# Expert pairs of a top-2 mixture layer from the seventh on: h turned a pair late, scatter and down products regrouped

## The chip, the cores and the metric

One core of a Trainium2 chip runs the whole layer. The metric is the device time of one launch in microseconds, median of the runs; lower is better. The kernel before takes 473.58 us, the median of 3 runs (473.19 to 473.99).

## The reference, cut to what matters

A hybrid encoder layer of 256 tokens and 1024 channels: a mixing sub-layer (convolution branch, windowed attention, gates, output projection), LayerNorm, and then a hierarchical mixture of 32 experts with hidden width 256, top-2 within one group of 8, and a last LayerNorm. Only the expert part is touched:

```python
for e in range(N_EXPERTS):
    hg, hu = jnp.split(t @ w_gate_up[e], 2, axis=-1)
    out = out + comb[:, e:e + 1] * ((jax.nn.silu(hg) * hu) @ w_down[e])
```

`comb` holds the two routing weights of each token and zeros elsewhere; all is in float32.

## The kernel before, in words

The five engines and the DMA queue of SyncE each have their own instruction list, written in order by hand and tied together by counting semaphores. The mixing part runs first. Then tokens are sorted by expert, and the experts are worked off in 16 pairs (2p, 2p+1), with 64 token places for each expert of a pair. A pair p passes through these steps:

- `gate_up(p)` (L1638, TensorE): 8 tiles of channels x 2 experts. Each matmul fills 64 columns of the array with the tokens of one expert and streams 512 weight columns; two such matmuls, one for each expert, run side by side. Each of the 16 matmuls shows as two records, so a pair has x32 records in 16 rounds of two, and a half of the weights x16 in 8 rounds. Output is `gu_bank(p)`, bank 0.
- `swish(p)` (L824, ScalarE), then `gate_times_up(p)` (L1263, VectorE), which gives h in `h_sb`; `h_ready` counts it.
- `turn_h(p)` (L1664, TensorE): two full-width transposes of h into `turn_bank`, bank 7. `copy_hT(p)` (L830, ScalarE) copies them to `hT`.
- `down_pair(p)` (L1676, TensorE): 64-column matmuls again, x16 records in 8 rounds, the first four rounds for half `c` = 0 of the 1024 outputs and the rest for half 1, from `hT` into `y_bank[c]`. `split_y_hi(p)` (L838, ScalarE) and `split_y_lo(p)` (L1277, VectorE) split y into a high and a low part, half by half.
- `scatter(p, u, c)` (L1699, L1700, TensorE): four full-width matmuls for each half c, which add y to the rows of its tokens in the accumulating banks 3 to 6. It waits for `y_lo_done` of that half.
- `slot_info(p + 1)` (L1622, TensorE): two tiny full-width matmuls that fetch token numbers and routing weights of the next pair; `copy_info` (L813, L816, ScalarE) copies them, and `products(p + 1)`, the body of `gate_up`, waits for that copy (`info_copied`).

TensorE's order for pair p from 2 on is one line each in `pair(p)`: gate/up of p, scatter of p-1 half 0, turn of p, scatter of p-1 half 1, slot info of p+1, down of p. Pair 1 differs: in it `turn_h(0)` is called in the middle of the gate/up products, between the two halves of the weights.

SyncE loads the weights: per pair four gate/up halves and two down matrices, 1 MB each, six transfers. There are three homes for each kind, so pair p can be loaded when pair p-3 has been read. The queue is worked off in order:

```python
            def refill(p):
                for c in range(2):
                    sp.wait_ge(gu_done if c else gu_half_done, p - RING + 1)
                    for e in (2 * p, 2 * p + 1):
                        load_half(e, c)
            def refill_down(p):
                sp.wait_ge(down_done, 2 * (p - RING + 1))
                for e in (2 * p, 2 * p + 1):
                    load_down(e)
            for p in range(RING + 2, PAIRS):
                refill(p)
                refill_down(p)
```

Of the kernel before, what the change touches and what calls it, by code (L numbers as in the profile page):

```python
# [14 lines left out]
P = 128  # L15
D = 1024
SEQ = 256
# [16 lines left out]
HT = HIDDEN // P  # L34
# [58 lines left out]
PAIRS = EXPERTS // 2  # L93
# [10 lines left out]
EXTRA, GU_HOMES = SLOTS, SLOTS + 2  # L104
LATE, FIRST, WD_HOMES = SLOTS, SLOTS + 2, SLOTS + 4
RING = 3


def gu_home_of(e):

    return (e % 2, 2 + e % 2, EXTRA + e % 2)[e // 2 % RING]


def gu_loads(e):

    return e // 2 // RING + 1


def wd_home_of(e):

    if e < 2:
        return FIRST + e
    return (LATE + e % 2, e % 2, 2 + e % 2)[e // 2 % RING]


def wd_loads(e):

    return 1 if e < 2 else (e // 2 + RING - 1) // RING

# [33 lines left out]
def encoder_kernel(nc, first, x, consts, dists, chan, rows, w_in, w_attn, w_conv, w_out, ln1, ln2, w_router,  # L163
                   w_gate_up, w_down, out):
    with ExitStack() as ctx:
        def sb(name, shape, dt=F32):
            return ctx.enter_context(nc.sbuf_tensor(name, shape, dt))

        def sem(name):
            return ctx.enter_context(nc.semaphore(name))  # L170
# [36 lines left out]
        load_i = sb("load_i", [1, 1], I32)  # L207
# [66 lines left out]
        def by_row(w):  # L274
# [47 lines left out]
        y_bank, turn_bank = [bank[1], bank[2]], bank[7]  # L322
# [47 lines left out]
        gu_half_done, gu_done, swish_done, h_ready, h_turned, hT_copied = (  # L370
            sem(n) for n in ("gu_half_done", "gu_done", "swish_done", "h_ready", "h_turned", "hT_copied"))
# [8 lines left out]
        def from_pair(p, n):  # L380

            return not isinstance(p, int) or p >= n

        def is_pair(p, n):
            return isinstance(p, int) and p == n
# [9 lines left out]
        def ln1_shift(k):  # L395

            return par[:, A_LN1 + KT + k:A_LN1 + KT + k + 1]

        def info_out(p):

            if is_pair(p, 0):
                return turn_bank[:, 0:6]
            return (bank[5] if is_pair(p, 1) else bank[0])[:, 0:6]

        def gu_bank(p):

            return bank[6] if is_pair(p, 1) else bank[0]
# [36 lines left out]
        def _(sp):  # L444
# [66 lines left out]
# [11 lines that stand above are left out]
# [112 lines left out]
        def _(act):  # L634
# [185 lines left out]
            def swish(p):  # L820
                act.wait_ge(gu_done, p + 1)
                if from_pair(p, 1):
                    act.wait_ge(h_ready, p)
                nc.scalar.activation(swished, gu_bank(p)[:, 0:HIDDEN], ACT.Silu).then_inc(swish_done, 1)  # L824
# [28 lines left out]
            def pair(p, u):  # L853
                swish(p)
                copy_hT(p)
                if p < PAIRS - 1:
                    copy_info(p + 1, 1 - u)
                split_y_hi(p)
# [20 lines left out]
            copy_sorted()  # L879
            copy_info(2, 0)  # L880
            split_y_hi(1)
            for p in range(2, PAIRS):
                pair(p, p % 2)
            load = act.value_load(load_i[0:1, 0:1], min_val=0, max_val=SEQ)
            with act.If(load > WIN):
                with act.Fori(0, EXPERTS) as e:
# [20 lines left out]
        def _(dve):  # L907
# [31 lines left out]
            done = [0]  # L939
# [353 lines left out]
            def pair(p, u):  # L1293
                gate_times_up(p, u)
                build_scatter(p, u)
                if p + 2 < PAIRS:
                    build_gather(p + 2, u)
                split_y_lo(p)
# [34 lines left out]
            split_y_lo(0)  # L1333
            copy_sorted()
            split_y_lo(1)
            for p in range(2, PAIRS):
                if p == PAIRS - 1:
                    load = dve.value_load(load_i[0:1, 0:1], min_val=0, max_val=SEQ)
                pair(p, p % 2)
            with dve.If(load > WIN):  # L1340
                with dve.Fori(0, EXPERTS) as e:
                    for u in range(2):
                        n = e * 2 + (PAIRS + u)
                        build_more(e, n, u)
                        gate_times_up(n, u)
                        build_scatter(n, u)
                        split_y_lo(n)
                dve.wait_ge(scattered, PAIRS + 2 * EXPERTS)
# [24 lines left out]
        def _(pe):  # L1373
# [244 lines left out]
            def slot_info(p, u):  # L1618

                pe.wait_ge(gat_built, p + 1)  # L1620
                for t in range(TT):
                    ins = mm(info_out(p), gat[u][:, t, :], info[u][:, t, :], start=(t == 0), stop=(t == TT - 1))  # L1622
                ins.then_inc(info_done, 1)

            def products(p, u, weights):

                if from_pair(p, 2):
                    pe.wait_ge(xg_ready, p - 1)
                if from_pair(p, 2):

                    pe.wait_ge(h_ready, p)
                    pe.wait_ge(info_copied, p + 1)
                for k in range(KT):
                    if is_pair(p, 0) and k % 2 == 0:
                        pe.wait_ge(first_copied, k // 2 + 1)
                    n = slice(k % (KT // 2) * 2 * HIDDEN, (k % (KT // 2) + 1) * 2 * HIDDEN)
                    for j in range(2):
                        ins = mm(gu_bank(p)[j * WIN:(j + 1) * WIN, :], xg[u][:, k, j * WIN:(j + 1) * WIN],  # L1638
                                 weights(j, k // (KT // 2), k % (KT // 2) == 0)[:, n], start=(k == 0), stop=(k == KT - 1))
                    if k == KT // 2 - 1:  # L1640
                        ins.then_inc(gu_half_done, 1)
                        if is_pair(p, 1):
                            turn_h(0)
                ins.then_inc(gu_done, 1)

            def gate_up(p, u):

                def weights(j, c, first):
                    e = 2 * p + j
                    if first:  # L1650
                        pe.wait_ge(gu_loaded[gu_home_of(e)][c], 16 * gu_loads(e))
                    return gu_home(e, c)

                products(p, u, weights)
# [5 lines left out]
            def turn_h(p):  # L1660
                pe.wait_ge(h_ready, p + 1)
                pe.wait_ge(info_copied, 2 if is_pair(p, 0) else p + 1)
                for k in range(HT):
                    ins = nc.tensor.transpose(turn_bank[:, k * P:(k + 1) * P], h_sb[:, k * P:(k + 1) * P], ident)  # L1664
                ins.then_inc(h_turned, 1)
# [14 lines left out]
            def scatter(p, u, c):  # L1680

                if c == 0:
                    pe.wait_ge(scatter_built, p + 1)
                if is_pair(p, 0):
                    pe.wait_ge(sums_by_dve if c else sums_by_act, TT)
                whole = is_pair(p, PAIRS - 1) and c == 1
                if whole:
                    pe.wait_ge(y_hi_done, 2 * PAIRS)
                else:
                    pe.wait_ge(y_lo_done, 2 * p + (c + 1 - unsplit(p)))  # L1690
                for t in range(TT):
                    dst = out_bank[2 * t + c][:]
                    s = scatter_matrix[u][:, t * P:(t + 1) * P]
                    n = slice(c * HALF, (c + 1) * HALF)
                    if whole:
                        ins = mm(dst, s.bitcast(F32), y_last, start=False, stop=True, skip_group_check=True)
                        ins.then_inc(scattered if t == TT - 1 else last_done, 1)
                        continue
                    mm(dst, s, y_hi[:, n], start=False, stop=False, skip_group_check=True)  # L1699
                    ins = mm(dst, s, y_lo[:, n], start=False, stop=True, skip_group_check=True)  # L1700
                    if c and t == TT - 1:
                        ins.then_inc(scattered, 1)
                    elif is_pair(p, PAIRS - 1):
                        ins.then_inc(last_done, 1)

            def down_pair(p):

                for e in (2 * p, 2 * p + 1):
                    pe.wait_ge(wd_loaded[wd_home_of(e)], 16 * wd_loads(e))
                down(p, lambda j: wd_home(2 * p + j))  # L1710

            def pair(p):
                u = p % 2
                gate_up(p, u)
                scatter(p - 1, 1 - u, 0)
                turn_h(p)
                scatter(p - 1, 1 - u, 1)
                if p < PAIRS - 1:
                    slot_info(p + 1, 1 - u)
                down_pair(p)  # L1720
# [14 lines left out]
            pe.wait_ge(xgT_even, KT // 2)  # L1735
            for c in range(2):
                scatter(0, 0, c)
            for p in range(2, PAIRS):
                pair(p)
            for c in range(2):  # L1740
                scatter(PAIRS - 1, 1, c)


            load = pe.value_load(load_i[0:1, 0:1], min_val=0, max_val=SEQ)
# [77 lines left out]
```

## Time and profile before

| what | value |
|---|---|
| median of 3 runs | 473.58 us |
| the profiled execution, its own time | 473.26 us |
| its span in the trace | 471.5 us |
| TensorE busy in the span | 98% |
| VectorE, ScalarE, GpSimd busy | 52%, 44%, 47% |
| gate/up of pair 6 starts | 329.92 us |
| down of the last pair starts | 455.71 us |

The span is the stretch that the trace covers; the profiled execution took 1.76 us more than it. TensorE's busy share is an upper reading, because the ends of matmuls are modelled; the start of each is recorded, so times below are read from start to start. In a timeline row the last column, where there is one, is the idle time of the engine before it and who ended it.

### The profile page before, as it was taken

What the parts mean: (1) busy time and instruction counts of PE and PEld (TensorE: products, weight loads), DVE (VectorE), ACT (ScalarE), POOL (GpSimd) and SP (SyncE); (2) the same over time, 40 slices, a digit from 0 to 9 for tenths busy, and PEclk for the clock granted to TensorE, in tenths of its full rate; (3) what the DMA queues carried; (4) which work ended last, traced back from release to release, by engine and by line L of the source; (5) the groups of instructions that cost most, each with busy time, mean ns of one, the idle gap of its engine ahead of it and who ended that gap; (6) DMA issues with size and microseconds to landing.
All of it is one profiled execution on the core that took longest, in us unless ns stands there. A gap on an engine that the chain in (4) does not pass through costs nothing.

```text
span 471.5 us, 7554 instructions
## 1 busy us (share of the span) xinstructions
PE 463.3 (98%) x2788; PEld 323.0 (69%) x2788; DVE 244.2 (52%) x543; ACT 208.9 (44%) x467; POOL 223.2 (47%) x190
## 2 busy tenths in 40 slices
PE   8999999999999999999999999999999999999994
PEld 7999999989999999998873544444444334444431
DVE  3089899868998566356377532222222222222115
ACT  4544555478975679454683422221211122222213
POOL 3998899946866578999546121111111001111002
PEclk9999999999999999999999999999999999999997
DMA  8899989634443345899947989999999999999922
GB/s 292 291 378 360 343 301 359 198 120 140 164 133 135 136 134 177 295 358 341 340 187 281 423 325 419 422 423 420 422 420 422 421 422 420 420 420 423 423 116 91
DMA packets 27093, 145.14 MB, mean 308 GB/s; under 512 B 3120, under 2 KB 3376, under 8 KB 14512
## 3 DMA queue, kind: packets, MB, share of 16 engines
q1 hardware_dynamic: 27056, 144.65, 78.9%
q8 instruction: 23, 0.38, 0.3%
q14 instruction: 14, 0.11, 0.1%
HBM read 143.59 MB, written 1.05 MB: 307 GB/s over the span
## 4 chain that ended last, share of the span: by engine, by line
PE 94%; ACT 3%; DVE 1%; issue 1%; POOL 0%; ACTq 0%; DVEq 0%; POOLq 0%
PE bank L1638 23%; PE bank L1379 14%; PE bank L1381 13%; PE bank L1380 13%; PE bank L1676 12%; PE bank L1699 4%; PE bank L1700 3%; PE bank L1459 1%; PE bank L1437 1%; PE bank L1407 1%; PE bank L1664 1%; DVE stat L1136 1%; PE bank L1613 1%; PE bank L1612 1%; PE bank L1447 1%
## 5 line engine op out<-in xcount | busy, mean ns | idle before, releaser
L576 POOL TENSOR_TENSOR w_lo<-raw,w_hi 128x512 fp32r<-128x512 f32 x140 | 182.8, 1324 | 44.0 <-ACT w_hi L647 41.0
L647 ACT CAST w_hi<-raw 128x512 fp32r<-128x512 f32 x140 | 85.3, 620 | 77.3 <-PE bank L1381 71.2
L1379 PE MATMUL bank<-x_hi,w_hi 128*128 128x256 f32 x400 | 115.5, 289 | 0.1
L1381 PE MATMUL bank<-x_hi,w_lo 128*128 128x256 f32 x400 | 113.1, 283 | 0.0
L1380 PE MATMUL bank<-x_lo,w_hi 128*128 128x256 f32 x400 | 113.1, 283 | 0.0
L932 DVE SCALAR_TENSOR_TENSOR bank<-slots,par,bank 128x256 f32<-128x256 f32 x232 | 92.3, 480 | 0.3
L605 POOL COPY raw<-gates 128x512 f32 x28 | 19.8, 709 | 144.7 <-PE bank L1638 133.5
L1638 PE MATMUL bank<-slots,raw 128*64 128x512 f32 x352 | 77.7, 593 | 0.0
L1379 PEld LDWEIGHTS bank<-x_hi,w_hi 128*128 128x128 f32 x400 | 76.6, 192 | 0.8 <-POOL w_lo L576 0.5
L1380 PEld LDWEIGHTS bank<-x_lo,w_hi 128*128 128x128 f32 x400 | 76.7, 192 | 0.3
L1381 PEld LDWEIGHTS bank<-x_hi,w_lo 128*128 128x128 f32 x400 | 76.7, 192 | 0.0
L1638 PEld LDWEIGHTS bank<-slots,raw 128*64 128x64 f32 x352 | 25.0, 137 | 48.9 <-issue 48.7
L1263 DVE SCALAR_TENSOR_TENSOR pT<-pT,kT,bank 128x256 f32<-128x256 f32 x16 | 7.7, 480 | 87.3 <-ACT pT L824 84.0
L1277 DVE TENSOR_TENSOR w_lo<-bank,w_hi 128x512 fp32r<-128x512 f32 x31 | 21.3, 691 | 57.9 <-ACT w_hi L838 57.9
L824 ACT ACTIVATE pT<-bank 128x256 f32<-128x256 f32 x16 | 6.2, 385 | 94.0 <-PE bank L1638 94.0
L1676 PE MATMUL bank<-slots,kT 128*64 128x512 f32 x160 | 36.5, 598 | 0.0
L1638 PE MATMUL bank<-extra,raw 128*64 128x512 f32 x80 | 35.2, 593 | 0.0
L1638 PE MATMUL bank<-spare,raw 128*64 128x512 f32 x80 | 35.2, 593 | 0.0
L838 ACT CAST w_hi<-bank 128x512 fp32r<-128x512 f32 x31 | 18.1, 586 | 37.9 <-PE bank L1676 33.3
L1699 PE MATMUL bank<-w_hi,w_lo 128*128 128x512 f32 x62 | 27.3, 440 | 0.0
L1638 PEld LDWEIGHTS bank<-extra,raw 128*64 128x64 f32 x80 | 10.9, 137 | 22.6 <-issue 22.6
L1700 PE MATMUL bank<-w_lo 128*128 128x512 f32 x62 | 24.5, 396 | 0.0
(234 smaller groups left out, 653.2 us busy)
## 6 DMA issues: line engine op xcount, KB each, us to landing
slots<-in_w_gate_up SPq DMA_DIRECT2D x44, 1024.0 KB, 12.5
raw<-in_w_in SPq DMA_DIRECT2D x45, 512.0 KB, 4.3
slots<-in_w_down SPq DMA_DIRECT2D x20, 1024.0 KB, 13.2
extra<-in_w_gate_up SPq DMA_DIRECT2D x10, 1024.0 KB, 13.4
spare<-in_w_gate_up SPq DMA_DIRECT2D x10, 1024.0 KB, 15.6
late<-in_w_down SPq DMA_DIRECT2D x10, 1024.0 KB, 16.2
raw<-in_w_attn SPq DMA_DIRECT2D x8, 512.0 KB, 3.3
raw<-in_w_conv SPq DMA_DIRECT2D x8, 512.0 KB, 3.8
```

The costliest lines, as they stand in the source:

```text
L576: nc.gpsimd.tensor_tensor(w_lo[:, n % SPLIT, m], raw[:, raw_of(b), m], w_hi[:, n % SPLIT, m].bitcast(F32), ALU.subtract).then_inc(w_lo_don ...
L605: ins = nc.gpsimd.tensor_copy(xg[u][:, :, j * WIN:(j + 1) * WIN], xgT[:, :, bass.ds(at, WIN)])
L647: nc.scalar.copy(w_hi[:, n % SPLIT, m], raw[:, raw_of(b), m]).then_inc(w_hi_done, 1)
L932: ins = nc.vector.scalar_tensor_tensor(dst, h_pad[:, i, tap:tap + SEQ], w, so_far, ALU.mult, ALU.add)
L1277: nc.vector.tensor_tensor(y_lo[:, n], y_bank[c][:], y_hi[:, n].bitcast(F32), ALU.subtract).then_inc(y_lo_done, 1)
L1379: mm(dst, ah, bh, start=first, stop=False, **kw)
L1380: mm(dst, ah, bl, start=False, stop=False, **kw)
L1381: return mm(dst, al, bh, start=False, stop=last, **kw)
L1638: ins = mm(gu_bank(p)[j * WIN:(j + 1) * WIN, :], xg[u][:, k, j * WIN:(j + 1) * WIN], weights(j, k // (KT // 2), k % (KT // 2) == 0)[:, n], ...
L1676: ins = mm(y_bank[c][j * WIN:(j + 1) * WIN, :], hT[:, k, j * WIN:(j + 1) * WIN], by_row(weights(j))[:, k, n], start=(k == 0), stop=(k == H ...
L1699: mm(dst, s, y_hi[:, n], start=False, stop=False, skip_group_check=True)
L1700: ins = mm(dst, s, y_lo[:, n], start=False, stop=True, skip_group_check=True)
```

## The change

From pair 6 on (`STAGGER = 6`, the seventh pair) the order on TensorE is: gate/up of p, with the turn of h of pair p-1 between its two halves (for p over 6); the scatter of pair p-2 in one piece (of pair 5 at p = 6, none at p = 7); slot info of p+1, now into bank 7; the down products of p-1 (none at p = 6). After the loop come the turn of pair 15, the scatter of pair 14, down of pair 15 and the scatter of pair 15. ScalarE's and VectorE's lists are regrouped to match. SyncE's and GpSimd's lists are not edited.

```diff
--- before.py
+++ after.py
@@ -104,6 +104,7 @@
 EXTRA, GU_HOMES = SLOTS, SLOTS + 2
 LATE, FIRST, WD_HOMES = SLOTS, SLOTS + 2, SLOTS + 4
 RING = 3
+STAGGER = 6
 
 
 def gu_home_of(e):
@@ -396,10 +397,16 @@
 
             return par[:, A_LN1 + KT + k:A_LN1 + KT + k + 1]
 
+        def staggered(p):
+
+            return isinstance(p, int) and STAGGER < p < PAIRS
+
         def info_out(p):
 
             if is_pair(p, 0):
                 return turn_bank[:, 0:6]
+            if staggered(p):
+                return turn_bank[:, HT * P:HT * P + 6]
             return (bank[5] if is_pair(p, 1) else bank[0])[:, 0:6]
 
         def gu_bank(p):
@@ -879,8 +886,18 @@
             copy_sorted()
             copy_info(2, 0)
             split_y_hi(1)
-            for p in range(2, PAIRS):
+            for p in range(2, STAGGER):
                 pair(p, p % 2)
+            for p in range(STAGGER, PAIRS):
+                if p > STAGGER:
+                    copy_hT(p - 1)
+                swish(p)
+                if p < PAIRS - 1:
+                    copy_info(p + 1, (p + 1) % 2)
+                if p > STAGGER:
+                    split_y_hi(p - 1)
+            copy_hT(PAIRS - 1)
+            split_y_hi(PAIRS - 1)
             load = act.value_load(load_i[0:1, 0:1], min_val=0, max_val=SEQ)
             with act.If(load > WIN):
                 with act.Fori(0, EXPERTS) as e:
@@ -1333,10 +1350,17 @@
             split_y_lo(0)
             copy_sorted()
             split_y_lo(1)
-            for p in range(2, PAIRS):
-                if p == PAIRS - 1:
-                    load = dve.value_load(load_i[0:1, 0:1], min_val=0, max_val=SEQ)
+            for p in range(2, STAGGER):
                 pair(p, p % 2)
+            for p in range(STAGGER, PAIRS):
+                gate_times_up(p, p % 2)
+                build_scatter(p, p % 2)
+                if p + 2 < PAIRS:
+                    build_gather(p + 2, p % 2)
+                if p > STAGGER:
+                    split_y_lo(p - 1)
+            load = dve.value_load(load_i[0:1, 0:1], min_val=0, max_val=SEQ)
+            split_y_lo(PAIRS - 1)
             with dve.If(load > WIN):
                 with dve.Fori(0, EXPERTS) as e:
                     for u in range(2):
@@ -1641,6 +1665,8 @@
                         ins.then_inc(gu_half_done, 1)
                         if is_pair(p, 1):
                             turn_h(0)
+                        if staggered(p):
+                            turn_h(p - 1)
                 ins.then_inc(gu_done, 1)
 
             def gate_up(p, u):
@@ -1735,8 +1761,23 @@
             pe.wait_ge(xgT_even, KT // 2)
             for c in range(2):
                 scatter(0, 0, c)
-            for p in range(2, PAIRS):
+            for p in range(2, STAGGER):
                 pair(p)
+            for p in range(STAGGER, PAIRS):
+                gate_up(p, p % 2)
+                if p != STAGGER + 1:
+                    done = p - 1 if p == STAGGER else p - 2
+                    for c in range(2):
+                        scatter(done, done % 2, c)
+                if p < PAIRS - 1:
+                    pe.wait_ge(hT_copied, p)
+                    slot_info(p + 1, (p + 1) % 2)
+                if p > STAGGER:
+                    down_pair(p - 1)
+            turn_h(PAIRS - 1)
+            for c in range(2):
+                scatter(PAIRS - 2, PAIRS % 2, c)
+            down_pair(PAIRS - 1)
             for c in range(2):
                 scatter(PAIRS - 1, 1, c)
 
```

## Rows read from the trace of the kernel before

**Rows 1.** Windows: us, busy PE PEld DVE ACT POOL, granted clock, DMA share, GB/s.

```profile
291.10:304.04 12.94, 12.94 (x62) 5.25 (x60) 3.38 (x7) 2.72 (x9) 1.44 (x2) 1.00 1.01 420
...
433.43:446.37 12.94, 12.94 (x62) 5.25 (x60) 2.13 (x4) 2.72 (x9) 0.00 (x0) 1.00 1.02 423
```

**Rows 2.** Timeline of TensorE over pair 3: start, length, line, count.

```profile
291.10 7.04 PE L1638 MATMUL bank<-slots,raw 128*64 128x512 f32 x32
298.07 0.50 PE L1699 MATMUL bank<-w_hi,w_lo 128*128 128x512 f32 x1
...
299.14 0.44 PE L1664 MATMUL bank<-con,pT 128*128 128x128 f32 x2
299.33 0.48 PE L1699 MATMUL bank<-w_hi,w_lo 128*128 128x512 f32 x1
...
300.12 0.40 PE L1700 MATMUL bank<-w_lo 128*128 128x512 f32 x1
300.35 0.28 PE L1622 MATMUL bank<-info,gat 128*128 128x6 f32 x2
300.56 3.65 PE L1676 MATMUL bank<-late,kT 128*64 128x512 f32 x16
```

**Rows 3.** Timeline of TensorE over pair 1, whose gate/up has a turn inside.

```profile
253.75 3.65 PE L1638 MATMUL bank<-slots,raw 128*64 128x512 f32 x16
257.33 0.44 PE L1664 MATMUL bank<-con,pT 128*128 128x128 f32 x2
257.70 3.65 PE L1638 MATMUL bank<-slots,raw 128*64 128x512 f32 x16
261.18 3.60 PE L1676 MATMUL bank<-gates,kT 128*64 128x512 f32 x16
```

**Rows 4.** Timeline of TensorE, the scatter of pair 0 in one piece, first and last of eight.

```profile
276.07 0.50 PE L1699 MATMUL bank<-w_hi,w_lo 128*128 128x512 f32 x1
...
277.80 0.39 PE L1700 MATMUL bank<-w_lo 128*128 128x512 f32 x1
278.11 0.64 PE L1638 MATMUL bank<-extra,raw 128*64 128x512 f32 x1
```

**Rows 5.** Timeline of TensorE, VectorE and ScalarE behind the gate/up of pair 6.

```profile
339.17 0.28 PE L1622 MATMUL bank<-info,gat 128*128 128x6 f32 x2
...
337.95 0.44 PE L1664 MATMUL bank<-con,pT 128*128 128x128 f32 x2
...
337.42 0.48 DVE L1263 SCALAR_TENSOR_TENSOR pT<-pT,kT,bank 128x256 f32<-128x256 f32 x1 [5.97 <-ACT pT L824]
...
340.11 0.20 ACT L816 ACTIVATION_READ_ACCUMULATOR kT<-bank 64x1 f32 x1
```

**Rows 6.** Timeline, down of pair 6 and the last VectorE split of its y.

```profile
339.37 3.65 PE L1676 MATMUL bank<-late,kT 128*64 128x512 f32 x16
...
343.69 0.69 DVE L1277 TENSOR_TENSOR w_lo<-bank,w_hi 128x512 fp32r<-128x512 f32 x1 [1.03 <-ACT w_hi L838]
```

**Rows 7.** Timeline of TensorE: end of gate/up 15, start of down 15.

```profile
453.34 0.50 PE L1699 MATMUL bank<-w_hi,w_lo 128*128 128x512 f32 x1
...
455.71 3.65 PE L1676 MATMUL bank<-late,kT 128*64 128x512 f32 x16
```

**Rows 8.** DMA issues of SyncE: timeline row, then size and us to landing.

```profile
272.48 0.33 SPq L457 DMA_DIRECT2D late<-in_w_down  x1
late<-in_w_down SPq DMA_DIRECT2D x1, 1024.0 KB, 4.8
...
337.36 0.43 SPq L448 DMA_DIRECT2D slots<-in_w_gate_up  x1
slots<-in_w_gate_up SPq DMA_DIRECT2D x1, 1024.0 KB, 18.4
...
418.85 2.13 SPq L448 DMA_DIRECT2D slots<-in_w_gate_up  x1
slots<-in_w_gate_up SPq DMA_DIRECT2D x1, 1024.0 KB, 26.4
```

## The prediction, made before the changed kernel ran

> **What bounds the kernel now.** I read the table of busy time by stretch first, cut at the starts of the gate/up products. Each of the twelve pairs 3 to 14 takes 12.94 us to within 0.01, TensorE is busy in all of it at a granted clock of 1.00 (2.4 GHz), VectorE in 3.4 and ScalarE in 2.7, and the DMA engines run full at 420 GB/s [rows 1]. So two things are near a limit: TensorE's list, and the weights, six transfers of 1 MB (6.29 MB) a pair, which take 15.0 us at 420 GB/s. That is more than 12.94, and is paid for by a head start that melts by 2.0 us a pair. Then the timelines, to see whether TensorE's pair holds any wait that a new order could take out. Pair 3: gate/up 291.10 to 298.07, 6.97 us; first half of the scatter to 299.14, 1.07; two transposes to 299.33, 0.19; second half to 300.35, 1.02; slot info to 300.56, 0.21; the down products take the other 3.48 [rows 1, 2]. The one wait is for h: VectorE ends h at 337.90 and the transposes start at 337.95 [rows 5]. How long did they wait? The scatter matmul before them is followed after 0.27 us (298.07 to 299.14 is 0.04 longer than a seam of 0.34 and three steps of 0.23 would be [rows 2, 4]). The wait is thus worth 0.04 us a pair. There is next to nothing for the change to win; what matters is what it adds.
>
> **What a seam costs on TensorE.** The 64-column products and the full-width ones don't follow each other freely. From the rows: sixteen rounds of gate/up that come after a down and end before a scatter take 6.97; eight rounds of pair 1's second half, after a transpose and before a down, 257.70 to 261.18, 3.48; eight with full-width work on both sides, 253.75 to 257.33, 3.58 [rows 2, 3]. One round r, entry a and exit b solve to r = 0.43, a = 0.05, b = 0.10. The scatter in one piece shows the other side: first step long, then 0.23 a matmul, 0.31 where a 64-column product follows (277.80 to 278.11) against 0.23 where slot info follows (300.12 to 300.35) [rows 2, 4].
>
> **The change, part by part.**
> Turn inside gate/up. Pair 1 has this already: an exit of 0.10, transposes 257.33 to 257.70, 0.37, an entry of 0.05: 0.52 us [rows 3]. h is ready long before in both, so no wait hides in it. Gate/up with a turn takes 6.97 + 0.52 = 7.49.
> Scatter in one piece. Before, the scatter with the turn in it takes 298.07 to 300.35, 2.28 [rows 2]. Eight in a row take 276.07 to 278.11, 2.04, of which the 0.31 at the end becomes 0.23 before slot info: 1.96 [rows 4]. Saved 0.32, the 0.04 of waiting among it.
> Nine turns (pairs 6 to 14) go into a gate/up and nine scatters (5 to 13) become one piece: 9 x (0.52 - 0.32) = +1.8 us. The new period is 13.14.
> The entry at p = 6. There slot info of 7 is followed at once by the gate/up of 7, which still waits for `info_copied`. Before, the down products of 3.48 us lay over ScalarE's copy. Slot info starts at 339.17, the copy's last instruction ends at 340.31, and a release takes 0.05 more: 1.19 after the start of slot info, where 0.21 is needed without the wait [rows 5]. Cost +0.98 us, once, and 0.05 for the additional entry into 64-column work. From p = 7 on, down of p-1 covers the copy again. Behind the waiting gate/up nothing else is held that isn't later by the same.
> The end. Before, 453.34 to 455.71, 2.37 us, lies between gate/up and down of pair 15 [rows 7]. Now down of 14 comes first: scatter of 13 before a 64-column product instead of slot info +0.08, and an exit from down to the turn +0.10. Then the turn, 0.19, scatter of 14 half 0, 1.02 (as 299.33 to 300.35), and half 1, which must wait for the last split of y just made. That split ends 343.69 + 0.69 - 339.37 = 5.01 after the start of down, with release 5.06 [rows 6]; half 0 is over at 3.58 + 0.19 + 1.02 = 4.79. Wait 0.27. Half 1 after it, before a 64-column product, 1.10. Together 2.58 against 2.37: +0.21. The copy of hT, which stands behind the splits on ScalarE, fits beneath half 1. All that comes after, down and scatter of 15 and the norm, is unchanged.
> Sum: 1.8 + 0.98 + 0.05 + 0.08 + 0.10 + 0.21 = +3.2 us.
>
> **ScalarE, VectorE, GpSimd.** Costed at nothing. Their work is the same, 3.4 us at most of a 13 us pair [rows 1]; h's copy now has half a gate/up of cover, the split of y lies under the next gate/up. GpSimd's copy follows gate/up of two pairs back and has a pair of time. The scatter matrix of p now waits for the scatter of p-2, about 2 us after gate/up, and is needed two pairs later.
>
> **The DMA queue.** SyncE's list is not edited, yet its waits move. The down weights of p wait for down of p-3, which now comes behind gate/up of p-2, and the gate/up weights of p+1 stand behind that wait in the queue. So six transfers go out in one burst at each end of a down. Does the queue run dry? First burst: down of 6 ends with the start of gate/up 8. Gate/up 6 starts at 329.92 as before, gate/up 7 at 329.92 + 6.97 + 1.96 + 0.21 + 0.98 = 340.04, and 7.54 + 0.21 + 3.48 later gate/up 8, at 351.3 (before: 355.80). A down transfer issued at 351.5 into an empty queue would land 4.8 us later, at 356.3; the last transfer of before issued ahead of it lands at 337.36 + 18.4 = 355.8, so in line it would land 2.5 later, 358.3 [rows 8]. It is early enough by 2.0 us, and the margin grows by 15.0 - 13.1 = 1.9 each pair. The landings stay where they are. What slides is need: gate/up 15 starts at 351.3 + 7 x 13.14 = 443.2 instead of 446.37, its second half at 447.1. The last transfer of that half lands at 418.85 + 26.4 = 445.25 [rows 8]. Spare: 1.9 us. No stall, but little room.
>
> **A price from the skill.** The Trainium skill's page "TensorE: Matmul & The Clock Gate", section "Back-to-back issue gap", has N/2.4 + 2.5 ns for a warm matmul; for two transposes of 128 columns that is an estimate of 0.11 us in place of the 0.52 that pair 1 shows, and the sum would be 9 x 0.41 = 3.7 lower, about -0.5 us, if the weights were there. The page "TensorEngine Tiling (Array Packing)", section "Key Properties", says that a change of tiling mode drains TensorE; this case's seams of 0.10 and 0.05 agree, and it speaks against this change. I take the trace's number.
>
> **A floor.** Even with free seams the weights bind. Gate/up 15's second half can't start before 445.25 + 0.05. From there come eight rounds with entry and exit 3.58, scatter 13 before a down 2.04, and 3.58 + 0.19 + 1.02 + 0.27 + 1.10 = 6.16 to the start of down 15: 457.1. Before it was 455.71 [rows 7]. So the new order ends +1.4 us late at the least, since it leaves a scatter and a down more behind the last gate/up.
>
> **The rivals.**
> A, seams free: the turn costs as little inside gate/up as between scatters, 0.19. Then the list gives 3.2 - 9 x 0.33 = +0.2, and the landing of the last weights holds it to +1.4: 475.0. For it: the turn's own 0.19 in [rows 2]. Against: [rows 3], the same instructions in the same place. 5 in 100.
> B, the other side, faster: as A, but with the transposes running beside the 64-column rounds. It decides from a price of 0.05 us a turn: 9 x (0.05 - 0.32) + 1.4 = -1.0, 472.5. It also needs the last gate/up weights 2.4 us sooner, with the DMA engines already full at 420 GB/s [rows 1], or it ends as A. 3 in 100.
> C, the queue runs dry at the bursts. If each of the six bursts up to the weights of pair 15 had a hole of 4.8 - 2.5 = 2.3 us, landings slip by 14, of which 1.9 is spare: +15, 489. Against: the margin of 2.0 at the first and more later. A hole at the first burst alone, 2.3 us, gives +3.6, 477.2. 5 in 100 together, nearly all on the second.
> D, the two waits come out shorter by half, because something of the copy or the split is quicker than before: -0.6, 476.2; within the range.
> Forecast, the sum above: 87 in 100.
>
> **How the numbers follow.** The profiled execution goes from 473.26 to 476.5, its span from 471.5 to 474.7. The median of the runs was 0.32 above that execution, so 473.58 + 3.2 = 476.8. Bounds: waits at half -0.6, seams at 0.45 or 0.60 instead of 0.52 -0.6 or +0.7, runs +-0.4 (as 473.19 to 473.99): 475.4 to 477.8; the lower end is taken to 475.2 for part of A. Within 0.2% (0.95 us, about what a measurement can tell from no change) is from 472.6 to 474.5, below the floor of 475.0: 3 in 100, the half of A in which runs or landings scatter down to it. Faster: 3, which is B. Slower: 94.
>
> **What the profile after would show.** Right: periods of 13.14 from gate/up 8 on; 7.49 for a gate/up with its turn, 0.37 for the turn; gate/up 7 about 1 us behind slot info, and gate/up 8 at 351.3; gate/up 15 at 443.2 with no gap in its middle; half 1 of scatter 14 some 0.3 late; down 15 at 458.9; no scatter or turn waiting in pairs 8 to 15. Wrong: a gap between the halves of gate/up 15 (the weights), GB/s under 420 at 350 to 360 (C), a turn of 0.2 with no seams (A), or a clock below 1.00 after the wait at 339.

## The result, and the profile after

The changed kernel takes 476.78 us, the median of 6 runs (476.57 to 477.53), against 473.58 (473.19 to 474.19, 6 runs): a ratio of 1.0071, interval 1.0061 to 1.0081. It is 3.2 us slower. The profiled execution took 476.75 us and its span is 474.9, 3.4 over the 471.5 of before.

The busy time by stretch first, over the entry at slot info 7, the period of pair 8 and that of pair 14 (us, then busy PE, PEld, DVE, ACT, POOL, granted clock, DMA share, GB/s):

```profile
338.95:340.35 1.40, 0.28 (x4) 0.22 (x2) 0.61 (x3) 0.79 (x5) 0.52 (x1) 1.00 1.01 421
351.68:364.81 13.13, 13.13 (x62) 5.26 (x60) 2.70 (x7) 2.71 (x9) 1.24 (x2) 1.00 1.01 421
430.45:443.57 13.12, 13.12 (x62) 5.27 (x60) 2.21 (x4) 2.72 (x9) 0.00 (x0) 1.00 1.02 423
```

The period is 13.13 us where it was 12.94 [rows 1], TensorE has no gap in it, the clock is 1.00 and the DMA engines run at 421 GB/s or more. The loss is in TensorE's own list, then, and not in the queue. The timeline of TensorE over gate/up 7 (start, length, line, count, and in brackets the idle time and who ended it):

```profile
338.95 0.28 PE L1646 MATMUL bank<-info,gat 128*128 128x6 f32 x2
340.35 3.65 PE L1662 MATMUL bank<-slots,raw 128*64 128x512 f32 x16 [1.12 <-ACT kT L823]
343.93 0.44 PE L1690 MATMUL bank<-con,pT 128*128 128x128 f32 x2
344.30 3.65 PE L1662 MATMUL bank<-slots,raw 128*64 128x512 f32 x16
347.88 0.38 PE L1646 MATMUL bank<-info,gat 128*128 128x6 f32 x2
348.20 3.65 PE L1702 MATMUL bank<-late,kT 128*64 128x512 f32 x16
```

The reader sees two things. Gate/up 7 waits for the copy of its slot info, 1.40 us after slot info started where [rows 2] have 0.21. And a gate/up with a turn in it is 3.58 + 0.37 + 3.58 here, as in pair 1 [rows 3]; from pair 8 on it comes after a down and takes 7.49 in all. The end of the same timeline:

```profile
443.57 3.60 PE L1662 MATMUL bank<-slots,raw 128*64 128x512 f32 x16
447.11 0.44 PE L1690 MATMUL bank<-con,pT 128*128 128x128 f32 x2
447.47 3.65 PE L1662 MATMUL bank<-slots,raw 128*64 128x512 f32 x16
451.06 0.50 PE L1725 MATMUL bank<-w_hi,w_lo 128*128 128x512 f32 x1
...
453.10 3.65 PE L1702 MATMUL bank<-slots,kT 128*64 128x512 f32 x16
456.68 0.44 PE L1690 MATMUL bank<-con,pT 128*128 128x128 f32 x2
456.88 0.48 PE L1725 MATMUL bank<-w_hi,w_lo 128*128 128x512 f32 x1
...
457.66 0.39 PE L1726 MATMUL bank<-w_lo 128*128 128x512 f32 x1
458.16 0.50 PE L1725 MATMUL bank<-w_hi,w_lo 128*128 128x512 f32 x1
...
459.29 3.65 PE L1702 MATMUL bank<-late,kT 128*64 128x512 f32 x16
```

Half 1 of scatter 14 starts 0.50 after the matmul before it instead of 0.23: the 0.27 for the split of y. Down 15 starts at 459.29 instead of 455.71 [rows 7]; gate/up 6 started 0.12 later in this trace (330.04), so the stretch between the two grew from 125.79 to 129.25, by 3.46 us. It holds the whole loss (the span grew by 3.4, the medians differ by 3.2). The last transfer of gate/up weights in this trace, its issue and the us to landing:

```profile
419.80 1.47 SPq L455 DMA_DIRECT2D slots<-in_w_gate_up  x1
slots<-in_w_gate_up SPq DMA_DIRECT2D x1, 1024.0 KB, 25.7
```

It landed at 445.5, and TensorE began the half that needs it at 447.47: 2.0 us to spare.

### The profile page after: what moved, and what is told of

Read it like the earlier page. It is cut to its first block, busy times and chain, and to the rows that moved or that the text cites. A ratio compares the mean times of both kernels' runs of the same rounds, so it can differ in the third digit from the quotient of the medians.

```text
span 474.9 us, 7563 instructions
## 1 busy us (share of the span) xinstructions
PE 464.7 (98%) x2788; PEld 323.3 (68%) x2788; DVE 242.3 (51%) x543; ACT 208.8 (44%) x467; POOL 222.1 (47%) x190
## 4 chain that ended last, share of the span: by engine, by line
PE 93%; ACT 3%; DVE 1%; issue 1%; POOL 1%; POOLq 0%; ACTq 0%; DVEq 0%
PE bank L1662 24%; PE bank L1403 13%; PE bank L1405 13%; PE bank L1404 13%; PE bank L1702 12%; PE bank L1725 4%; PE bank L1726 3%; PE bank L1483 1%; PE bank L1461 1%; PE bank L1431 1%; PE bank L1690 1%; DVE stat L1153 1%; PE bank L1637 1%; PE bank L1636 1%; PE bank L1471 1%
## 5 line engine op out<-in xcount | busy, mean ns | idle before, releaser
L1403 PE MATMUL bank<-x_hi,w_hi 128*128 128x256 f32 x400 | 115.4, 288 | 0.0
L612 POOL COPY raw<-gates 128x512 f32 x28 | 18.5, 661 | 143.0 <-PE bank L1662 131.8
L1662 PE MATMUL bank<-slots,raw 128*64 128x512 f32 x352 | 79.1, 595 | 1.1 <-ACT kT L823 1.1
```

The costliest lines, as they stand in the source:

```text
L612: ins = nc.gpsimd.tensor_copy(xg[u][:, :, j * WIN:(j + 1) * WIN], xgT[:, :, bass.ds(at, WIN)])
L1403: mm(dst, ah, bh, start=first, stop=False, **kw)
```

## The experiments

Each was timed in turn with the kernel before on the same chip. Ratios are to that kernel, with 95% intervals; its median was 473.22 beside the first four runs and 473.64 beside the other four. Since single runs scatter by several tenths, the stretch from gate/up 6 to down 15 in the profile is given too, before 125.79 and changed kernel 129.25.

**The turn back between the halves of the scatter.** `turn_h(p - 1)` from pair 8 on, in the changed kernel (ScalarE's `copy_hT` goes behind `swish` with it; "..." marks what is left out of the edit):

```diff
-                        if staggered(p):
+                        if is_pair(p, STAGGER + 1):
                             turn_h(p - 1)
...
                         scatter(done, done % 2, c)
+                        if c == 0 and p > STAGGER:
+                            turn_h(p - 1)
```

> The changed order, but from pair 8 on the turn of the pair before stands between the two halves of the scatter again (only the one in gate/up 7 stays). Seam theory: eight turns cost 0.20 us less each, so -1.6 us against the changed kernel, 475.2 us, with periods of 12.94 us and pair 8 still started early. Rival, that the time comes from the bursts of transfers or the late freeing of the down homes: nothing changes, 476.8 us.

Measured 476.17 us (4 runs, 475.07 to 476.61), ratio 1.0061 (1.0045 to 1.0078). That misses the 475.2 of the seam theory, and the median alone would fit the rival. The profiled execution is the fastest of the four, 475.07, and its stretch is 127.74. In it the period fell further than either theory had it, to 12.84. One period, and the timeline of TensorE in pair 9:

```profile
377.21:390.05 12.84, 12.84 (x63) 5.33 (x60) 2.70 (x7) 2.72 (x9) 1.24 (x2) 1.00 1.02 424
...
371.34 0.50 PE L1727 MATMUL bank<-w_hi,w_lo 128*128 128x512 f32 x1
...
372.14 0.39 PE L1728 MATMUL bank<-w_lo 128*128 128x512 f32 x1
372.37 0.38 PE L1692 MATMUL bank<-con,pT 128*128 128x128 f32 x2
372.50 0.48 PE L1727 MATMUL bank<-w_hi,w_lo 128*128 128x512 f32 x1
```

Scatter half 0 takes 1.03 and the turn 0.13, against 1.07 and 0.19 in [rows 2]: the same instructions in the same place, with an h that was ready a pair ago. So of the 0.32 us that the prediction gave to turn and seams between scatters, 0.10 was a wait for h. Eight turns at 13.13 - 12.84 = 0.29 are 2.3 us, yet the stretch shrank by 1.5. The other 0.8 came back in gate/up 15:

```profile
441.41 7.82 PE L1664 MATMUL bank<-slots,raw 128*64 128x512 f32 x32
449.16 0.50 PE L1727 MATMUL bank<-w_hi,w_lo 128*128 128x512 f32 x1
```

7.75 us from start to start instead of 6.97. The issue of its last weights, with the us to landing:

```profile
419.39 1.94 SPq L455 DMA_DIRECT2D slots<-in_w_gate_up  x1
slots<-in_w_gate_up SPq DMA_DIRECT2D x1, 1024.0 KB, 26.1
```

They landed at 445.5, the time of the prediction's floor: TensorE had come to them 0.7 too early. The seams are thus shown by the period, and what a lighter list wins is taken back by the weights. In the other three runs, 0.9 to 1.5 us slower than this one, these weights may have landed later still, as the next experiment's did; no trace of them is there to show it.

**Slot info of 7 ahead of scatter 5.**

```diff
                 gate_up(p, p % 2)
+                if p == STAGGER:
+                    pe.wait_ge(hT_copied, p)
+                    slot_info(p + 1, (p + 1) % 2)
                 if p != STAGGER + 1:
...
-                if p < PAIRS - 1:
+                if STAGGER < p < PAIRS - 1:
```

> The changed order, but at p = 6 the slot info of pair 7 goes ahead of the scatter of pair 5, so that the copy of it is covered by 1.96 us of scatter. Theory: the wait of gate/up 7, 1.40 us from slot info to gate/up where 0.21 is needed, goes away, -1.2 us, 475.6 us. Rival: gate/up 7 then waits for something else (h of pair 6, its tokens), 476.5 to 476.8 us.

Measured 476.74 us, ratio 1.0068 (1.0051 to 1.0085); the stretch is 129.01. The wait at the entry is gone: scatter 5 is followed directly by gate/up 7. But nothing was won, and the time of the rival came out for a reason that neither theory named. The profile shows it in gate/up 15, on TensorE's timeline:

```profile
446.42 0.44 PE L1690 MATMUL bank<-con,pT 128*128 128x128 f32 x2
446.79 4.49 PE L1662 MATMUL bank<-slots,raw 128*64 128x512 f32 x16
```

and in the issue of its last transfer, with the us to landing:

```profile
421.26 2.12 SPq L455 DMA_DIRECT2D slots<-in_w_gate_up  x1
slots<-in_w_gate_up SPq DMA_DIRECT2D x1, 1024.0 KB, 26.3
```

The second half takes 4.42 to the next start instead of 3.58; its last transfer landed at 421.26 + 26.3 = 447.6. The whole trace lies 0.5 later (gate/up 6 at 330.42), so that is 1.8 later than in [rows 8]. With the landing of [rows 8] this kernel would not have waited: it came to these weights at 446.8.

Is the late landing the doing of this edit? The first transfer issued after the start of gate/up 6 tells, here before and then with slot info first:

```profile
330.13 0.33 SPq L457 DMA_DIRECT2D slots<-in_w_down  x1
slots<-in_w_down SPq DMA_DIRECT2D x1, 1024.0 KB, 13.1
...
330.63 0.33 SPq L464 DMA_DIRECT2D slots<-in_w_down  x1
slots<-in_w_down SPq DMA_DIRECT2D x1, 1024.0 KB, 15.1
```

It was issued 0.21 us after the start of gate/up 6 in both, and needed 13.1 us in one and 15.1 in the other. All that stands ahead of it in the queue was issued earlier, while the two kernels ran the same lists, so the queue was 2 us behind before the edit could act. What this run shows is how thin the spare is, and not the full floor.

**Staggered from pair 10 instead of 6** (`STAGGER = 10`).

> The changed order from pair 10 on instead of 6: five turns inside gate/up instead of nine. Seam theory: -4 x 0.20 = -0.8 us, 476.0 us, the rest of the loss (entry and end, 1.4 to 1.6 us) unchanged. Rival, one-off costs alone: 476.8 us. Rival, costs in proportion to the staggered pairs alone: 3.2 x 4/9 less, 475.4 us.

Measured 476.48 us, ratio 1.0064 (1.0047 to 1.008). The stretch is 128.50, 0.75 under the changed kernel, which is the 0.8 of the seam theory; the medians alone (0.3 apart) would not tell it from the rival of one-off costs. The rival of costs in proportion, 475.4, is out: the lower end of the interval, 1.0047, lies above it. Entry and end cost what they did: slot info 391.32 to gate/up 392.72 is 1.40 again.

**The transposes at two places of gate/up.**

```diff
+                    if staggered(p) and k in (1, KT // 2 + 1):
+                        turn_part(p - 1, k // (KT // 2))
...
-                        if staggered(p):
-                            turn_h(p - 1)
```

> The changed order with the two transposes at two places of gate/up, one after the second channel tile and one after the sixth: the same work, one more pair of seams for nine pairs. Seam theory: exit 0.10, one transpose of about 0.20, entry 0.05, twice, is 0.70 us instead of 0.52, so +0.18 x 9 = +1.6 us, 478.4 us. Rival, that the transposes cost what they cost wherever they stand: 476.8 us.

Measured 479.24 us, ratio 1.0121 (1.0104 to 1.0138), the stretch 131.98. The same work with one more pair of seams costs 2.7 us more in the trace, 0.30 a pair, 2.5 by the medians. Timeline of pair 9:

```profile
365.95 1.89 PE L1662 MATMUL bank<-slots,raw 128*64 128x512 f32 x8
367.77 0.33 PE L1690 MATMUL bank<-con,pT 128*128 128x128 f32 x1
368.03 3.65 PE L1662 MATMUL bank<-slots,raw 128*64 128x512 f32 x16
371.61 0.33 PE L1690 MATMUL bank<-con,pT 128*128 128x128 f32 x1
371.87 1.94 PE L1662 MATMUL bank<-slots,raw 128*64 128x512 f32 x8
373.74 0.50 PE L1733 MATMUL bank<-w_hi,w_lo 128*128 128x512 f32 x1
```

One transpose alone holds the place for 0.26, two together for 0.37. The rival of an equal cost anywhere is out. Of the 0.30, 0.12 was not expected, and the rows say where it lies: exits and entries are as priced (1.82, 3.58 and 1.87 us for four, eight and four rounds of 0.43), but a transpose alone takes 0.26 and not 0.20.

**Both edits at once.**

> Both edits at once: turn between the halves of the scatter from pair 8 on, and slot info of 7 ahead of the scatter of 5. Theory of TensorE's list alone: another 1.2 us less than with the turn moved alone, about 1.0 us over or under the kernel before. Theory of the weights' landing as a floor: the last gate/up half of pair 15 lands at about 445.3 us in the trace whatever TensorE does, so nothing is won against the turn moved alone; the wait in gate/up 15 grows from 0.8 to 2.0 us and the kernel stays 1.9 to 2.3 us over the one before.

Measured 476.05 us (7 runs, 474.50 to 477.39), ratio 1.0046 (1.0029 to 1.0062). The list alone would have given a time near the kernel before; it is 2.4 above it. The profiled execution took 476.47, with a stretch of 129.20. Here the trace names the wait itself:

```profile
441.49 4.45 PE L1664 MATMUL bank<-slots,raw 128*64 128x512 f32 x18
446.95 3.65 PE L1664 MATMUL bank<-slots,raw 128*64 128x512 f32 x14 [1.01 <-DMA slots<-in_w_gate_up]
```

Gate/up 15 takes 9.04 instead of 6.97, which is 2.07 of waiting, and gate/up 14, at 8.20, has another 1.2. So the floor held, but not at its expected place: the last transfer landed at 446.9 and not at 445.3, and the wait is 3.3 us in all where 2.0 was expected. Here too the queue was late from the start: the transfer issued at 330.01 took 15.0 us.

**Both edits, and the queue reordered**: gate/up halves of p ahead of the down weights of p-1.

```diff
             for p in range(RING + 2, PAIRS):
                 refill(p)
-                refill_down(p)
+                if p < STAGGER + RING - 1:
+                    refill_down(p)
+                elif p > STAGGER + RING - 1:
+                    refill_down(p - 1)
+            refill_down(PAIRS - 1)
```

> As with both edits, and SyncE's list from pair 8 on puts the gate/up halves of a pair ahead of the down weights of the pair before, so that the last gate/up half lands some 5 us sooner. Floor theory: the wait in gate/up 15 is gone, and the time is that of TensorE's list, within 0.5 us of the kernel before. Rival: the wait only moves, to the down products of pair 14 or 15, and 1 to 2 us remain.

Measured 473.71 us, ratio 1.0 (0.999 to 1.001), stretch 125.88. Gate/up 15 on the timeline:

```profile
440.57 7.04 PE L1668 MATMUL bank<-slots,raw 128*64 128x512 f32 x32
447.54 0.50 PE L1731 MATMUL bank<-w_hi,w_lo 128*128 128x512 f32 x1
```

Its last transfer, issue and us to landing:

```profile
410.76 6.30 SPq L455 DMA_DIRECT2D slots<-in_w_gate_up  x1
slots<-in_w_gate_up SPq DMA_DIRECT2D x1, 1024.0 KB, 29.9
```

It lands at 440.7, six us sooner than with both edits, and the wait is gone; it did not move to the down products, which have 3.48 or 3.58 everywhere. One reordering of transfers, with TensorE's list untouched, took the ratio from 1.0046 to 1.0, and the two intervals don't meet. That settles that the landing of the weights was what held the kernel.

**The same, staggered from pair 3** (`STAGGER = 3`).

> As the kernel with both edits and the new queue order, staggered from pair 3 on instead of 6. Three more periods of 12.84 instead of 12.94: -0.3 us against that kernel if the queue has enough of a head start by pair 3; some us slower if the transfers run dry there, which would show as DMA rates under 420 GB/s between 300 and 340 us.

Measured 473.55 us, ratio 1.0002 (0.9992 to 1.0012): no difference that this measurement can tell, and the 0.3 expected is less than it can. The DMA rate is 334 GB/s between 290 and 300 us and 421 or more from there, so the queue ran short once, and no gap on TensorE followed.

**The kernel before, its turn one matmul later.**

```diff
                     mm(dst, s, y_hi[:, n], start=False, stop=False, skip_group_check=True)
+                    if turn is not None and t == 0:
+                        turn_h(turn)
...
                 scatter(p - 1, 1 - u, 0)
-                turn_h(p)
-                scatter(p - 1, 1 - u, 1)
+                scatter(p - 1, 1 - u, 1, turn=p)
```

> The kernel before, with its turn of h one matmul later, after the fifth of eight scatter matmuls instead of the fourth, in pairs 2 to 15. With a turn that never waits for h the staggered order with the turn between the halves had a period of 12.84 us, 0.10 under the kernel before. Theory: that gain belongs to h being ready and not to the stagger, so it can be had here: 14 x 0.10 = -1.4 us, a ratio of 0.997. Rival: h is no reason, or hT is copied too late for the down products: 0 or slower.

Measured 472.07 us (12 runs), ratio 0.9978, interval 0.9967 to 0.9989: faster than both kernels; against the one before by 1.0 us by the ratio and 1.6 by the medians, 1.4 expected. The two figures differ because the 12 runs fall in two groups, seven of 471.60 to 472.12 and five of 473.24 to 473.55, and the second is only some 0.2 us under the median of the kernel before (473.64). The profiled execution is of the first group. What holds the second back isn't shown. Two pairs by stretch:

```profile
342.20:355.06 12.86, 12.86 (x62) 5.33 (x60) 3.38 (x7) 2.72 (x9) 1.45 (x2) 1.00 1.01 422
432.13:444.98 12.85, 12.85 (x63) 5.34 (x61) 2.12 (x4) 2.72 (x9) 0.00 (x0) 1.00 1.01 421
```

And the seam in its timeline:

```profile
350.45 0.38 PE L1664 MATMUL bank<-con,pT 128*128 128x128 f32 x2
350.58 0.48 PE L1702 MATMUL bank<-w_lo 128*128 128x512 f32 x1
```

The turn takes 0.13, the period 12.84 to 12.86. What the staggered order had to offer, an h that is ready, costs a few lines to get in the old order.

## Why the prediction was right, point by point

The forecast was 476.8 us, and 476.78 was measured. That the two meet so closely is luck, as the six runs span 476.57 to 477.53 and the trace's stretch grew by 3.46 where 3.2 was summed; that the mechanism was right is not. By its steps:

- **The period** was to be 13.14 and is 13.13. Gate/up with its turn 7.49, turn 0.37, scatter in one piece 1.95: all as worked out. That the place and not the work is paid for is shown from both sides, by the turn moved out (12.84) and by the turn taken apart (0.30 a pair more).
- **One reading of [rows 2] and [rows 5] was wrong in size.** The prediction said of the wait for h that it "is thus worth 0.04 us a pair". It was worth 0.10: 0.04 ahead of the first transpose and 0.06 in the step behind it, 0.19 against 0.13. The loss of the change was not touched, because the change gave away both. But the sentence "There is next to nothing for the change to win" hid a gain of 1.0 to 1.6 us in the kernel before.
- **The entry** was priced at 0.98 us and cost 1.19 (1.40 - 0.21). The copy ended at 340.09 as expected, but gate/up began 0.26 behind it and not 0.05. The prediction took a release to be one wait; here two wait instructions of TensorE stand between the end of the copy and the first weight load, the one for `info_copied` (L1656) and one for the weights (L1677), 0.05 us each and 0.1 apart (line, sequencer of TensorE, count, length in ns, first and last start; then the weight load as a timeline row):

```profile
L1656 PEldq EVENT_SEMAPHORE  x1: 51/51/51, 340.1 to 340.1; - x1
...
L1677 PEldq EVENT_SEMAPHORE  x1: 51/51/51, 340.2 to 340.2; - x1
...
340.32 0.23 PEld L1662 LDWEIGHTS bank<-slots,raw 128*64 128x64 f32 x4 [1.17 <-POOL raw L612]
```

The timeline names GpSimd for this load, but its copy had ended at 339.5, and ScalarE's came last. The slot info of pair 8, which stands between gate/up 7 and down 6, took 0.32 where 0.21 was put. The entry's 0.2 and this 0.1, less 0.1 for periods of 13.13, are the difference between the 3.2 of the sum and the 3.46 of the trace.
- **The end**: half 1 of scatter 14 waited 0.27, as worked out.
- **The queue** did not run dry; 421 GB/s throughout, and the last gate/up half landed at 419.80 + 25.7 = 445.5, against 445.25 in the forecast, with TensorE there at 447.5. Rival C is out. The spare was thinner than the forecast had it, though: counted from the start of gate/up 6, this landing came at 115.4 us here, but at 117.1 in other traces, and TensorE was there at 117.4.
- **Rivals A and B**, free seams, are refuted by the same rows, and by the transposes in two places. Rival D did not come: neither wait was shorter than worked out. The floor under A is shown by four runs: three in which TensorE came early and waited for these weights (turn back between the halves, slot info first, both edits), and the one in which only the transfers were reordered. The prediction had it at one fixed time; it moves by up to 1.8 us.
- **The price from the Trainium skill**, page "TensorE: Matmul & The Clock Gate", section "Back-to-back issue gap", an estimate of 0.11 us for the two transposes, was not seen inside gate/up: 0.52 was. The same section says that its formula under-counts at 128 columns and gives about 81 ns a matmul in a stream with weight loads, an estimate of 0.16 us. Between scatter matmuls the trace has 0.13 to 0.19, inside gate/up 0.37 and the seams. The rule of the Trainium skill's page "TensorEngine Tiling (Array Packing)", section "Key Properties", that a change of tiling mode drains TensorE, agrees in direction; no run here tells a drain from another cause of the seams.
- **The bounds** of the range, added up as they are listed, are 475.2 to 477.9 and not 475.4 to 477.8; nothing hangs on it.

Open: what sets the landing of the last gate/up transfer. With the order of transfers unchanged and the change in the list at pair 6 or later, it came 115.3 to 115.7 us after the start of gate/up 6 in four traces (before, changed, turn back between the halves, staggered from pair 10) and 117.1 to 117.2 in three (slot info first, both edits, transposes at two places). In two of these three the queue was already late before pair 6, where the kernels are the same, so the edits aren't the cause there; what is, and how often it comes, one trace of each kernel can't say.

## What to carry to other kernels

Price a move by start-to-start distances at a seam of the same kind in the same trace, on both sides of it; the same two transposes cost 0.13 or 0.37 us here by their neighbours alone, and 0.19 with an input that came late. A wait can hide inside the step behind it, so a short wait on the busiest engine is best tested by letting the awaited work come a matmul earlier. And where transfers are near their limit, work out how much is left to do after the last of them lands: an order that leaves more is slower by that, however short its list. That landing is not one number: leave it some 2 us of spare, as it moved by 1.8 here.

## What was not expected of the hardware

- Between scatter matmuls two transposes back to back take 0.13 us in the list when their input is ready early and 0.19 when it comes 0.05 before them. Behind down products they take 0.20 though h was ready 4.6 us before (456.68 to 456.88).
- One transpose between 64-column products holds the place for 0.26 us, two for 0.37.
- Where a matmul waits on several semaphores, the waits can be instructions of their own, and they are paid after the release: the first 64-column matmul started 0.26 us after the end of what it waited for, with two such instructions in between (the entry at pair 7, and 1.40 from slot info again when staggered from pair 10). A transpose in [rows 5] and a scatter matmul in the changed kernel (458.11 to 458.16), which hold their wait themselves, started 0.05 after.
- The last of a row of queued transfers landed up to 1.8 us apart from trace to trace, counted from gate/up 6, though the DMA engines moved 421 GB/s in all of them from there on.
